# Router logits in four column groups, GLU bias on VectorE, a bf16 token list, first expert loads in two steps, and other orders in the attention's head and in the last loop

### What is the reference?

```python
h = rms_norm(x, norm_mix_w) * (1 + sc_m) + sh_m
z = h @ w_in                                  # 1024 tokens, D = 1024
fq, fk, fv, ff, su, hq, hf, hi, hg = jnp.split(z, IN_OFFSETS, axis=-1)
o_fox  = rms_norm(fox_attention(fq, fk, fv, log_sigmoid(ff + bias)), w)   # 6 heads x 64
y      = gelu(s5_scan(su))                                                # 256 wide
o_s5   = rms_norm(y * sigmoid(y @ glu_w + glu_b), w)
o_hgrn = rms_norm(hgrn2(hq, hf, hi), w) * silu(hg)                        # 6 heads x 64
x = x + g_m * (concat[o_fox, o_s5, o_hgrn] @ w_out)
h = rms_norm(x, norm_ffn_w) * (1 + sc_f) + sh_f
probs = softmax(h @ router_w + router_b)      # 16 experts in 4 groups
# best group by its two best experts, then these two, weights normalised
x = x + g_f * sum_over_the_2_chosen(w_e * (silu(h @ w_gate[e]) * (h @ w_up[e])) @ w_down[e])
return rms_norm(x, final_norm_w)              # x is 1024 x 1024, float32
```

### Which lines change?

- Router: the bias product (one row) is dropped and the bias is added by VectorE when it takes the logits. Instead of h2T (128 columns) as the stationary operand and 16 columns of weights moving, 32 columns of router weights are stationary in column group k mod 4 and the 128 tokens of h2T move. Four partial sums, at partitions 32g, go over ScalarE to SBUF (`parts`) and are added by one product with a matrix of diagonals; even and odd tiles use banks 6 and 7.
- GLU: the eight bias products are dropped; VectorE adds the bias from PSUM into SBUF, and the sigmoid then works in place.
- Token list: `place` and `number` are bf16. The token number is split into two parts (the row in the tile, and the tile's offset), so that there are 32 bf16 products where there were 16 float32 ones.
- Expert loads of row tiles 0 and 1 are unconditional. The down weights of row tile 0 wait for its gate_up weights; those of row tile 1 are issued after ScalarE has taken the first transposed rows.
- Attention: ScalarE's six Exp of the HGRN2 norm and VectorE's six multiplications by them stood ahead of the first attention step; now one of each goes with attention steps 0 to 5 (VectorE's one step later). The scaling of w_out moves from steps 9 to 16 to steps 12 to 19.
- Last loop: VectorE's final multiplication of tile i stands after the sums of tile i+2 and no longer after those of tile i+1.

```diff
@@ -196,7 +196,8 @@
         router_w = late[:, FOX_H + KD:FOX_H + KD + KD * NE].rearrange("p (k e) -> p k e", e=NE)
-        router_b = late[0:1, FOX_H + KD + KD * NE:]
+        router_b = late[:, FOX_H + KD + KD * NE:]
+        router_w2 = [late[:, FOX_H + KD + NE * k:FOX_H + KD + NE * k + 2 * NE] for k in range(KD)]
@@ -238,7 +239,7 @@
         glu_w = cut(ra, 11520, 2, S5_W)
-        glu_b = ra[0:1, 12032:12288]
+        glu_b = ra[:, 12032:12288]
@@ -300,6 +301,7 @@
         sq2 = cut(ra, 8192, D)
+        parts = [cut(ra, 10240 + P * i, P) for i in range(2)]
@@ -313,7 +315,9 @@
 
-        place, number = cut(rd, 0, 2 * NT, P), cut(rd, 2 * NT * P, 2 * NT, 32)
+        place = rd[:, 0:NT * P].bitcast(BF16).rearrange("p (n s) -> p n s", s=P)
+        tile_is = cut(rd, 1024, 2 * NT, 32)
+        number = rd[:, 1536:2048].bitcast(BF16).rearrange("p (part n s) -> p part n s", part=2, s=32)
@@ -395,7 +399,8 @@
                 e = [sp.value_load(load_e[0:1, bass.ds(2 * t + c, 1)], min_val=0, max_val=NE - 1) for c in range(2)]
-                new = [sp.value_load(load_new[0:1, bass.ds(2 * t + c, 1)], min_val=0, max_val=1) for c in range(2)]
+                first = isinstance(t, int) and t < 2
+                new = [None if first else sp.value_load(load_new[0:1, bass.ds(2 * t + c, 1)], min_val=0, max_val=1) for c in range(2)]
@@ -403,7 +408,11 @@
                     s = 2 * (j % 2) + c
-                    sp.dma_start(wgu[s], A["gate_up"][bass.ds(e[c], 1)].rearrange("o p k n -> (o p) k n"), cond=new[c]).then_inc(sem(f"gu_in{s}"), 16)
+                    w = A["gate_up"][bass.ds(e[c], 1)].rearrange("o p k n -> (o p) k n")
+                    if first:
+                        sp.dma_start(wgu[s], w).then_inc(sem(f"gu_in{s}"), 16)
+                    else:
+                        sp.dma_start(wgu[s], w, cond=new[c]).then_inc(sem(f"gu_in{s}"), 16)
@@ -584,8 +593,8 @@
                                bank(4 + b).rearrange("p (m s c) -> p m s c", m=4, s=S5_L), ACT.Gelu_apprx_tanh).then_inc(sem("s5_gelu"), 1)
-            act.wait_ge(step("s5_glu_mm"), nth("s5_glu_mm"))
-            act.activation(s5_gate.rearrange("p s n -> p (s n)"), bank(4, 4), ACT.Sigmoid).then_inc(step("s5_gate"), 1)
+            act.wait_ge(step("s5_biased"), nth("s5_biased"))
+            act.activation(s5_gate, s5_gate, ACT.Sigmoid).then_inc(step("s5_gate"), 1)
@@ -636,8 +645,9 @@
                 act.activation(hg_r[u], bank(HB_O[u]), ACT.Ln, bias=cst[:, C_EPS:C_EPS + 1]).then_inc(sem("hg_powers"), 1)
-            for u in range(len(HG_U)):
-                act.wait_ge(sem("hg_powers"), 6 + u + 1)
+            act.wait_ge(sem("hg_powers"), 12)
+
+            def head_power(u):
@@ -682,12 +692,14 @@
                         exps(2 * p + 2 + g)
+                if p < len(HG_U):
+                    head_power(p)
...
                     fox_power(0)
-                if 9 <= p < 9 + KD:
-                    k = p - 9
+                if 12 <= p < 12 + KD:
+                    k = p - 12
@@ -699,6 +711,12 @@
             act.wait_ge(sem("f_pv"), len(pairs))
+            def take_part2(i):
+                act.wait_ge(sem("route_part"), i + 1)
+                if i >= 2:
+                    act.wait_ge(sem("route_mm"), i - 1)
+                act.copy(parts[i % 2], bank(6 + i % 2)[:, 0:P]).then_inc(sem("route_sb"), 1)
+
@@ -706,8 +724,11 @@
                 if i >= 2:
-                    act.wait_ge(sem("route_mm"), i - 1)
+                    act.wait_ge(sem("route_part"), i - 1)
                 act.copy(h2T[i % 2][:, 0:4], bank(4).rearrange("p (k t) -> p k t", t=P)).then_inc(sem("h2T_act"), 1)
+                if i >= 1:
+                    take_part2(i - 1)
+            take_part2(NT - 1)
@@ -736,17 +757,23 @@
                 e = [act.value_load(load_e[0:1, bass.ds(2 * t + c, 1)], min_val=0, max_val=NE - 1) for c in range(2)]
-                new = [act.value_load(load_new[0:1, bass.ds(2 * t + c, 1)], min_val=0, max_val=1) for c in range(2)]
+                first = isinstance(t, int) and t < 2
+                new = [None if first else act.value_load(load_new[0:1, bass.ds(2 * t + c, 1)], min_val=0, max_val=1) for c in range(2)]
...
                     s = 2 * (j % 2) + c
-                    act.dma_start(wdn[s], A["down"][bass.ds(e[c], 1)].rearrange("o p k n -> (o p) k n"), cond=new[c]).then_inc(sem(f"dn_in{s}"), 16)
+                    w = A["down"][bass.ds(e[c], 1)].rearrange("o p k n -> (o p) k n")
+                    if first:
+                        act.dma_start(wdn[s], w).then_inc(sem(f"dn_in{s}"), 16)
+                    else:
+                        act.dma_start(wdn[s], w, cond=new[c]).then_inc(sem(f"dn_in{s}"), 16)
...
             act.wait_ge(step("expert_ready"), nth("expert_ready"))
+            act.wait_ge(sem("gu_in0"), 16)
+            act.wait_ge(sem("gu_in1"), 16)
             load_down(0, 0)
-            act.wait_ge(sem("row_in0"), 16)
             act.wait_ge(sem("weights_set"), 2)
+            take_rows(0, 0)
             load_down(1, 1)
-            take_rows(0, 0)
@@ -944,6 +971,9 @@
 
+            dve.wait_ge(step("s5_glu_mm"), nth("s5_glu_mm"))
+            dve.wait_ge(sem("glu_in"), 16)
+            dve.tensor_tensor(s5_gate, bank(4, 4).rearrange("p (s n) -> p s n", s=S5_L), glu_b.unsqueeze(1).to_broadcast([P, S5_L, S5_W]), ALU.add).then_inc(step("s5_biased"), 1)
@@ -1043,12 +1073,11 @@
             dve.tensor_copy(pick16[0:96], cst[0:96, C_DIAG:C_DIAG + FOX_H].unsqueeze(2).to_broadcast([96, FOX_H, P])).then_inc(sem("mask16"), 1)
-            for u, (m, r) in enumerate(HG_U):
+            def head_scale(u):
+                m, r = HG_U[u]
...
                 dve.wait_ge(sem("hg_powers"), 12 + u + 1)
-                dve.wait_ge(sem("hg_gated"), u + 1)
                 dve.tensor_tensor(cHg[:, m, rs], cHg[:, m, rs], hg_r[u], ALU.mult).then_inc(sem("cHg_ready"), 1)
-
@@ -1091,6 +1120,8 @@
                     take_turned(2 * p + g)
+                if 1 <= p <= len(HG_U):
+                    head_scale(p - 1)
@@ -1123,7 +1154,7 @@
                 if i >= 2:
-                    dve.wait_ge(sem("route_mm"), i - 1)
+                    dve.wait_ge(sem("route_part"), i - 1)
@@ -1131,7 +1162,10 @@
             dve.wait_ge(sem("route_mm"), NT)
-            link(dve.tensor_copy(L, bank(6)[:, 0:P]))
+            for par in range(2):
+                last = dve.tensor_tensor(L.rearrange("p (i two e) -> p i two e", two=2, e=NE)[:, :, par], bank(6 + par)[:, 256:256 + 4 * NE].rearrange("p (i e) -> p i e", e=NE),
+                                         router_b.unsqueeze(1).to_broadcast([P, 4, NE]), ALU.add)
+            link(last)
@@ -1207,9 +1241,12 @@
             link(dve.scalar_tensor_tensor(out=rest, in0=whole, scalar=-float(P), in1=slots, op0=ALU.mult, op1=ALU.add))
-            link(dve.tensor_tensor(number, b3(whole, 32), cst[:, C_J:C_J + 32].unsqueeze(1).to_broadcast([P, 2 * NT, 32]), ALU.is_equal))
-            for v in (number[:, 0:NT], number[:, NT:]):
-                dve.tensor_tensor(v, v, b3(cst[:, C_TOK:C_TOK + NT], 32), ALU.mult).then_inc(sem("numbered"), 1)
+            link(dve.tensor_scalar(rs_[11][:, 0:NT], cst[:, C_TOK:C_TOK + NT], cst[:, C_TOK:C_TOK + 1], None, ALU.subtract))
+            link(dve.tensor_tensor(tile_is, b3(whole, 32), cst[:, C_J:C_J + 32].unsqueeze(1).to_broadcast([P, 2 * NT, 32]), ALU.is_equal))
+            dve.tensor_scalar(number[:, 0], tile_is, cst[:, C_TOK:C_TOK + 1], None, ALU.mult).then_inc(sem("numbered"), 1)
+            for h in range(2):
+                v = slice(NT * h, NT * h + NT)
+                dve.tensor_tensor(number[:, 1, v], tile_is[:, v], b3(rs_[11][:, 0:NT], 32), ALU.mult).then_inc(sem("numbered"), 1)
@@ -1254,14 +1291,14 @@
 
-            for i in range(NT + 1):
+            for i in range(NT + 2):
...
                     dve.scalar_tensor_tensor(out=x2[:, i], in0=y_b[b], scalar=wgt_b[:, i:i + 1], in1=x2[:, i], op0=ALU.mult, op1=ALU.add).then_inc(sem("x3_ready"), 1)
-                if i >= 1:
-                    c = i - 1
+                if i >= 2:
+                    c = i - 2
@@ -1432,9 +1469,8 @@
                 o = psum[:, 2048 + S5_W * st:2048 + S5_W * (st + 1)]
-                pe.matmul(o, ones[0:1], glu_b, start=True, stop=False)
                 for c in range(2):
-                    mm = pe.matmul(o, s5_yT[:, c, st], glu_w[:, c], start=False, stop=(c == 1))
+                    mm = pe.matmul(o, s5_yT[:, c, st], glu_w[:, c], start=(c == 0), stop=(c == 1))
@@ -1678,29 +1714,40 @@
                 pe.wait_ge(sem("h2T_dve"), i + 1)
-                o = bank(6)[:, NE * i:NE * (i + 1)]
-                pe.matmul(o, ones[0:1], router_b, start=True, stop=False)
+                if i == 1:
+                    pe.wait_ge(sem("fox_power"), 3)
                 for k in range(KD):
-                    mm = pe.matmul(o, h2T[i % 2][:, k], router_w[:, k], start=False, stop=(k == KD - 1))
-                mm.then_inc(sem("route_mm"), 1)
```

(19 more changed lines are left out.)

### Where does the old version spend its time?

How to read it: one execution, slowest core, us unless ns; L and a number is a source line. 1 busy time by engine, 2 the same in 40 slices (tenths; PEclk the granted TensorE clock), 3 DMA queues, 4 the chain that set the end, 5 groups by cost and what they waited for, 6 DMA issues and landing times.

```text
span 1193.1 us, 15496 instructions
## 1 busy us (share of the span) xinstructions
PE 1024.0 (86%) x6100; PEld 535.6 (45%) x6100; DVE 449.1 (38%) x797; ACT 213.6 (18%) x402; POOL 123.2 (10%) x138
## 2 busy tenths in 40 slices
PE   3797999999999997878888999952799999999910
PEld 1685346554555444754555454542233333333300
DVE  5462110510113198958675321235022222222137
ACT  5200100011002230565653110100000000000002
POOL 1000200000000011201000112211000000000055
PEclk9889999999999999789999999965799999999965
DMA  9726740110101000035000000015886748647565
GB/s 386 263 72 199 190 127 32 53 40 15 53 3 50 1 2 3 2 153 201 1 1 1 18 36 36 35 54 228 371 299 266 260 170 318 236 170 304 195 242 215
DMA packets 47071, 158.11 MB, mean 133 GB/s; under 512 B 3178, under 2 KB 27770, under 8 KB 41507
## 3 DMA queue, kind: packets, MB, share of 16 engines
q1 hardware_dynamic: 32864, 98.09, 21.9%
q10 hardware_dynamic: 6628, 33.24, 7.3%
q0 software_dynamic: 7520, 25.95, 6.7%
HBM read 227.26 MB, written 21.23 MB: 208 GB/s over the span
## 4 chain that ended last, share of the span: by engine, by line
PE 80%; DVE 9%; DMA 3%; issue 3%; POOL 2%; ACT 2%; ACTq 0%; POOLq 0%; SPq 0%; DVEq 0%
PE psum L1367 17%; PE psum L1735 14%; PE psum L1665 9%; PE psum L1722 7%; PE psum L1363 7%; PE psum L1361 3%; PE psum L1580 2%; PE psum L1609 2%; PE psum L1710 2%; DMA region_d<-in_gate_up 2%; POOL region_a L512 2%; PE psum L1684 1%; PE psum L1622 1%; PE psum L1329 1%; PE psum L1584 1%
## 5 line engine op out<-in xcount | busy, mean ns | idle before, releaser
L1367 PE MATMUL psum<-region_b,region_c 128*128 128x512 f32 x480 | 210.8, 597 | 0.0
L1367 PEld LDWEIGHTS psum<-region_b,region_c 128*128 128x128 f32 x480 | 90.7, 191 | 111.3 <-issue 110.6
L1735 PE MATMUL psum<-region_d,region_c 128*64 128x512 f32 x384 | 87.6, 610 | 5.4 <-DMA region_d<-in_gate_up 5.4
L1735 PE MATMUL psum<-region_a,region_c 128*64 128x512 f32 x384 | 87.1, 607 | 2.2 <-ACT region_c L719 2.2
L1665 PE MATMUL psum<-region_c,region_d 128*128 128x512 f32 x192 | 86.8, 595 | 0.0
L1363 PE MATMUL psum<-region_c,region_b 128*128 128x384 f32 (+1 forms) x256 | 83.6, 489 | 0.0
L1241 DVE TENSOR_TENSOR region_d<-region_d,psum 128x256 f32<-128x256 f32 x24 | 10.1, 421 | 162.7 <-ACT region_d L729 162.7
L1363 PEld LDWEIGHTS psum<-region_c,region_b 128*128 128x128 f32 x256 | 48.5, 190 | 34.2 <-issue 0.2
L1235 DVE TENSOR_TENSOR region_c<-psum,region_e 128x1024 f32<-128x1024 f32 x24 | 29.4, 1225 | 71.4 <-PE psum L1722 71.4
L1665 PEld LDWEIGHTS psum<-region_c,region_d 128*128 128x128 f32 x192 | 35.9, 190 | 42.7 <-issue 42.7
L729 ACT ACTIVATE region_d<-psum 128x256 f32<-128x256 f32 x24 | 9.2, 384 | 251.8 <-PE psum L1735 251.8
(11 more groups left out here) (337 smaller groups left out, 1306.7 us busy)
## 6 DMA issues: line engine op xcount, KB each, us to landing
region_a<-in_gate_up SPq DMA_DIRECT2D x24, 2048.0 KB
region_d<-in_gate_up SPq DMA_DIRECT2D x24, 2048.0 KB
region_a<-in_down ACTq DMA_DIRECT2D x24, 1024.0 KB
region_d<-in_down ACTq DMA_DIRECT2D x24, 1024.0 KB
region_d<-in_ada_w SPq DMA_DIRECT2D x16, 1024.0 KB, 7.4
y_d<-region_c ACTq DMA_DIRECT2D x24, 512.0 KB, 3.1
region_c<-in_w_in SPq DMA_DIRECT2D x6, 1536.0 KB, 7.7
region_d<-in_x SPq DMA_DIRECT2D x4, 1024.0 KB, 10.5
```

Of the source, the lines that this page charges most:

```text
L1367: mm = pe.matmul(bank(u % WIN_BANKS), ring[:, k, m * P:(m + 1) * P], hT[:, k, 512 * h:512 * h + 512], start=(k == 0), stop=(k == KD - 1))
L1735: mm = pe.matmul(bank(j % 2)[SUB * c:SUB * c + SUB], rowT[j % 2][:, k, SUB * c:SUB * c + SUB], wgu[2 * (j % 2) + c][:, k], start=(k == 0), ...
```

### How long did it take before?

| what | value |
|---|---|
| time, median of 3 (lowest to highest) | 1192.27 us (1191.74 to 1194.18) |
| the profiled execution: its time, its span | 1194.93 us, 1193.1 us |
| busy in the span: PE, DVE, ACT, POOL | 86%, 38%, 18%, 10% |
| the chain that ended last, by engine | PE 80%, DVE 9%, DMA 3%, issue 3% |
| mean granted TensorE clock | 0.928 of full speed |

### What happened to the run time?

Run time went down by 2.3%.

| | before | changed |
|---|---|---|
| time, median of 4 (lowest to highest) | 1192.24 us (1191.74 to 1194.18) | 1164.64 us (1158.23 to 1169.75) |
| ratio | | 0.9767, 95% interval 0.9737 to 0.9798 |
| profiled execution: time, span | 1194.93, 1193.1 us | 1158.23, 1156.4 us |

A forecast was written before the change was run, and what follows sets the result against it. TensorE was taken to bound router and GLU, a chain and transfers the entry to the experts, VectorE and GpSimd in turns the last loop. Gains 7 + 3.5 + 3.5 + 2 + 1.5 + 2.5 = 20 us gave 1172 us, range 1165 to 1180.

The forecast's parts named there:

- GLU bias: GLU: dropping 16 instructions of 256 columns saves 3.5 us; the bias on VectorE hides behind projections.
- Token list and first loads: Entry to the experts: one bf16 pass instead of two saves 3.3 us, mostly lost; 1.5 us counted, nothing for the loads.
- an earlier gather meets saturated transfers: Entry to the experts: DMA engines are saturated, so an earlier gather mostly meets the first loads; 1.5 us counted.
- Attention: Attention's begin: moved VectorE and ScalarE work saves some 4.5 us; VectorE, busiest for several later steps, leaves net 2 us.
- Router in the loop: w_out loop: four overlapping column groups take 0.8 us, the sum 0.25; 1.0 us saved seven times, 7 us.
- Last tiles: Router of the last two tiles at half clock, 3.5 us each: new ScalarE copies and waits leave 3.5 us gain.
- Last loop: Last loop: sums fill VectorE's 4.24 us wait, later norm waits go, output buffers take some back; 2.5 us gain.

### Why was the prediction wrong?

The kernel went from 1192.24 to 1164.64 us; forecast were 1172 us, within 1165 to 1180. The direction and the places of the gain were right, the sum of 20 us was too small by 7.6, and the time lies 0.4 us below the range. The main cause of the measured gain is time taken off TensorE (7.0 us at the router in the w_out loop, 6.5 at the GLU) and off the serial chain between the w_out loop and the experts (4.3 us at the last tiles' router, 4.0 at the entry to the experts); the attention gave 3.5 and the last loop 3.4. These are 28.7 us, by stretches of the traces. The steps that failed are the price of the GLU's bias (3.0 us too low) and the gain put on the token list and the first loads (2.5 us too low).

- **GLU bias, forecast 3.5 us, measured 6.5: the largest mis-sized term.** The step that failed priced the bias by columns alone, 16 instructions at half of 0.43 us. Put back alone, the bias products brought the GLU from 6.9 to 13.4 us; with bias products of 128 rows it took 10.4. So 3.0 us are changes between products of one row and of 128, 0.19 us each. The Trainium skill states in "TensorEngine Tiling (Array Packing)", under Key Properties, that a change of the tiling mode drains TensorE; the two measurements agree if a one-row product counts as another mode, which no run here shows by itself. VectorE's addition hid behind TensorE's other work, as forecast: from the end of the GLU's products to the decay logits it was 49.8 us before and after.
- **Token list and first loads, forecast 1.5 us together and nothing for the loads, measured 4.0.** This is the stretch from VectorE's load flags to TensorE's first product of the second row tile, 41.8 us before and 37.8 in the middle of seven traces with both changes. Two errors. The forecast let the list fall from 7.0 to 3.7 us, as one pass of TensorE instead of two; it fell to 1.0. The number of passes didn't fall at all, as there are twice as many products: 32 before and 32 after. But a float32 pass took 219 ns and a bf16 pass 32 ns, not half. The Trainium skill, "TensorE: Matmul & The Clock Gate", section Weight-path perf modes, says that weights other than float32, 128 of them, are loaded in a faster way on their own; the rows agree with it, at 0.10 us against 0.33 for one load of 128 x 128 weights at half clock. The second error is the judgement that an earlier gather meets saturated transfers, which was right only for the loads of before. With those and the bf16 list the stretch took 41.1 us, and the gather of the first rows 11.8 instead of 6.3. With the new loads and the float32 list it took 45.9 us, as the DMA engines stood nearly idle for some 4 us: the down weights were held back until gate_up had landed, and the list wasn't ready. Alone the list gains 0.7 us and the loads lose 4.1; together they gain 4.0, since the early gather fills the gap that the held-back down weights leave.
- **Attention, forecast 2 us net (4.5 at the begin, of which VectorE gets 2.5 back), measured 2.6 for the order.** This comes from two kernels in which GpSimd's two multiplications of 1024 columns stood behind the attention: from the first product of the HGRN2 norm to the w_out loop they took 132.3 us with the old order and 129.7 with the new. The new order began the third step 4.7 us sooner, and from the tenth step on every step 2.6 us sooner. Of these, 0.8 us go with a spell at half clock at the begin, 6.8 us long with the old order and 3.4 with the new; at 6.8 us in both, the order is worth 1.8 us, and VectorE gets 2.9 back. So this term was right as far as it went. In the kernels as they are the difference is mixed with something that the prediction never named: GpSimd's two multiplications stretch VectorE's beside them from about 0.5 to some 2.4 us. With the old order the attention took 137.6 us with this overlap and 132.3 without it, 5.3 us more, which includes what 3.4 us at half clock right behind the overlap cost. The change moved them to later steps, where they cost 4.2 to 5.9 in four traces and 0.5 in the changed kernel's own. The gain there was 7.4 us, but 2.0 to 3.7 in the others.
- **Router in the loop, forecast 7 us, measured 7.0, by two errors that cancel.** I counted seven tiles at 1.0 us. There are five gaps between w_out products that hold the router; four of them shrank by 1.36 us and the first, without a sum, by 1.55. The estimates of 0.8 us for the four column groups and 0.25 for the sum were high: four groups took 0.65 us in all, the sum 0.14, and here too a one-row bias product left. That the number came out is luck.
- **Last tiles, forecast 3.5 us, measured 4.3 to 5.2.** At half clock the router's 16 instructions went from 3.5 to 1.04 us; ScalarE's copy and the sum behind each took 0.8 us back. The larger gain stands in traces where the clock was full again for 3.4 us meanwhile.
- **Last loop, forecast 2.5 us, measured 3.4.** The mechanism was as told: the sums fill VectorE's wait of 4.24 us, of which 1.76 are left, and the wait for an output buffer takes 1.55 us back. Up to the last final multiplication 2.7 us are gained; another 0.8, which the sum did not have, lies between it and the end.
- **The range.** Its low edge had room for 7 us above the sum's gain, which is less than the terms missed together. The same kernel ran from 1158.23 to 1169.75 us with a mean granted clock from 0.941 down to 0.931; the time before, from 1191.74 to 1194.18 in its first runs, showed nothing of that; later runs of that same kernel went from 1187.11 to 1197.88. With a miss of 0.4 us beside such a spread, that the time fell outside the range and not just inside is chance; that the sum was too small is not.

Not settled: the times of the kernels with one part undone (1166.1 to 1171.4 us) differ by no more than their spread, so the size of each part rests on stretches of single traces, the two with GpSimd moved on one run each. The router and the last loop were not undone by themselves; their gains are read from the traces before and after. What sets how many of VectorE's multiplications GpSimd meets was not tried.

### What carries over to other kernels?

Price a product by what stands beside it, too: one-row bias products between full ones cost nearly twice their columns, and VectorE adds the bias for nothing if TensorE has other work meanwhile. Where a transfer is held back so that an urgent one goes through, see that the urgent one is there in time: the shorter list and the held-back loads gained 4.0 us together, and alone 0.7 and minus 4.1. Before a gain is put down to an edit, look for what else moved: where GpSimd's two multiplications fell on steps of VectorE they cost 4.2 to 5.9 us, more than the 2.6 us that the reordering itself gained.

### What did the runs show of the hardware?

- A change between one-row and 128-row float32 products of 256 columns cost 0.19 us of TensorE, at full clock (10.4 against 13.4 us for 48 instructions).
- A bf16 pass with 128 x 128 weights and 32 columns took 32 ns at half clock, a float32 pass of the same shape 219 ns; the load of the weights alone took 0.10 and 0.33 us.
- Four column groups passed 16 float32 instructions of 128 columns in 0.65 us at full clock and in 1.04 us at half.
- VectorE's multiplication of 512 or 640 float32 columns, 0.49 or 0.55 us alone, took 2.4 to 2.75 us beside a GpSimd multiplication of 1024 columns, and 1.60 us where it started 1.0 us later than GpSimd's. The Trainium skill, "SBUF — State Buffer", section "SBUF: two separate sides", says that GpSimd and VectorE share a pair of ports under a lock held for the whole instruction, so that the other blocks; the rows agree, as the stretched instruction ends 0.28 us (512 columns) or 0.35 us (640) after the GpSimd one that it met, in all fifteen cases of eight traces. In one of them VectorE's had begun 0.05 us ahead of GpSimd's and was stretched all the same.
- The gather of the first row tile took 5.7 to 6.3 us beside the end of the first gate_up load, 7.76 us beside down weights issued at the same moment, and 11.84 us where gate_up and down weights had been issued together 7 us ahead of it.
- In code that was the same in all kernels, the time to the GLU went from 350.6 to 358.4 us in ten traces.
